# Expert weights as whole rows in one ring, low parts of dense weights in place, and a first gate chunk in pieces of 112, 8 and 8 partitions

## The chip, the cores and the metric

The kernel runs on one core of a Trainium2 chip. The metric is the device time of one execution in microseconds (us), as the median of several runs. Engines are called by their names in the profile: PE (TensorE), PEld (its weight load), DVE (VectorE), ACT (ScalarE), POOL (GpSimd), SP (SyncE, which here only issues transfers). Sixteen transfer engines move data between HBM and SBUF.

## What is computed

Two transformer layers on 256 tokens of width 1024, all in fp32. Layer 0 is windowed attention with sinks and a dense SwiGLU of hidden width 3584; layer 1 is a Mamba2 block and a mixture of eight SwiGLU experts of the same hidden width, two of them chosen per token. A final norm follows. The part that matters here:

```python
def swiglu(h, w_gu, w_down):
    g, u = jnp.split(h @ w_gu, 2, axis=-1)
    return (jax.nn.silu(g) * u) @ w_down

def moe_swiglu(h, w_router, w_gu, w_down):
    logits = (h @ w_router).astype(jnp.float32)
    top_v, top_i = lax.top_k(logits, TOP_K)
    gates = jax.nn.softmax(top_v, axis=-1)
    combine = jnp.sum(jax.nn.one_hot(top_i, N_EXPERTS) * gates[..., None], axis=-2)
    out = jnp.zeros_like(h)
    for e in range(N_EXPERTS):
        out = out + combine[..., e:e + 1] * swiglu(h, w_gu[e], w_down[e])
    return out
```

One expert has `w_gu` of 1024 x 7168 and `w_down` of 3584 x 1024, 44.04 MB; the eight have 352 MB. The dense weights ahead of them are some 90 MB.

## The kernel before

**Dense part.** Every dense weight passes through a list `stream` of 84 chunks of at most 128 x 2048 numbers (1 MB). A chunk n is loaded into slot n % 6 of `ring` (RING is 6), ACT copies it to `w_hi` (L504, three slots, SPLIT), rounded to the PE's faster format, and DVE writes the rest, ring minus `w_hi`, to `w_lo` (L1441, three slots of its own). PE then makes three products per piece: hi x hi, lo x hi, hi x lo (L797 to L799), and adds one to `chunk_used` when a chunk is done. ACT and DVE run up to three chunks ahead of PE. SP issues all 84 loads in order (L368), from the seventh on waiting for `lo_ready`: a ring slot is free as soon as DVE has written the low part of the chunk that was in it. The last eight chunks (from SO0 = 76, `ssm_w_out`) are the output product of the Mamba2 block; MOE0 = 84 is the end of the dense part.

**Experts.** Their weights are used as they are, in fp32, by PE as the moving operand, with 32 columns of tokens as weights and four quarters of the PE array side by side. A router sorts each expert's tokens into up to 96 rows; GROUPS gives each place p in the order of experts two groups of 32 rows or three: experts 1, 3 and 5 in the order have three, the other five have two. An expert has 46 chunks: gate, then up, for hidden columns of a first set (8 chunks each of 128 x 2048 numbers), gate and up for a second set (8 each of 128 x 1536), then 14 chunks of two down rows per partition (128 x 2048). For each gate or up chunk PE runs, per group, four matmuls of 512 or 384 columns (L1302); for each down chunk, per group, eight of 256 columns (L1318). In the trace each fp32 matmul stands as two records, with as many weight loads. ACT takes Silu of the gate sums (L757), DVE multiplies with up and transposes to `m_hT` (L1998, L2002); `rows_next` gathers the next expert's token rows (L1273), `rows_back` adds an expert's output to `h` (L1292).

**The experts' buffer.** It has 19 slots of 8 KB per partition: 15 lie over the dense ring, `w_lo`, `w_hi` and the `hT` buffers, two each are `e_late` and `e_top`. Chunk i goes to slot `SLOT_OF[i % 19]` (L268). SP issues these loads after all dense ones (L381): chunks 0 to 18 as soon as the dense work has freed their place, each later one when PE has used the chunk 19 before it.

**Order around the start of the experts.** PE's last output product is followed by the router: transposes of `h` (L812, L823), logits (L1223), sums and ranks on DVE, then `first_rows` (L1252), which gathers the first expert's 64 rows, copied to `xgT` by ACT in eight pieces (L740). PE starts the first expert's gate when the first four pieces are there. `gain_row` gets the second norm's gain from ACT's queue while the dense part still runs, and the final norm's gain at the start of the experts (L746).

**The end.** The last two down chunks are waited for together (`down((12, 13))`); then copies to `yg`, four matmuls back to token order (L1377), the residual add, the final norm and the store.

Of the kernel before, what the change touches and what calls it, by code (L numbers as in the profile page):

```python
# [71 lines left out]
BLOCKS = 4  # L72
SETS = ((0, 512), (4 * 512, 384))
# [4 lines left out]
LATE_AT = 32768  # L78
TOP_AT = 57856
KT = FF // P  # L80
LAYER_CHUNKS = 32 + KT // 2
ROUND_CHUNKS = E * LAYER_CHUNKS


def build(nc, x, positions, ln_mix, ln_ffn, ln_final, swa_w_qkv, swa_b_qkv, swa_sinks, swa_w_o,
# [11 lines left out]
    with ctx:  # L97
# [34 lines left out]
        def phase(**shapes):  # L132

            with ExitStack() as held:
                return [held.enter_context(nc.sbuf_tensor(name, [P, *s[0]], s[1], align_bytes=ALIGN))[:]
                        for name, s in shapes.items()]

        e_ring, = phase(e_ring=((CONTIGUOUS, SLOT), F32))
        ring = sb("ring", [P, RING, SLOT])
        w_lo = sb("w_lo", [P, SPLIT, SLOT], F32R)  # L140
        w_hi = sb("w_hi", [P, SPLIT, SLOT], F32R)


        decay_mov, decay_stat, after, ident_r = phase(
            decay_mov=((TT, REP, P), F32R), decay_stat=((2, 3, P), F32R), after=((P,), F32R), ident_r=((P,), F32R))
        hT, hT_hi, hT_lo = (sb(name, [P, KD, T], dt)[:] for name, dt in (("hT", F32), ("hT_hi", F32R), ("hT_lo", F32R)))
# [4 lines left out]

        def loads_until(n):

            return sum(16 * len(stream[m]) for m in range(n % RING, n + 1, RING))

        e_loaded = [(slot_loaded[SLOT_OF[r]], loads_until(MOE0 - RING + SLOT_OF[r])) if SLOT_OF[r] < RING else
                    (sem(f"e_loaded{r}"), 0) for r in range(ERING)]

        def loads_of(r):

            return len(range(r, ROUND_CHUNKS, ERING))

        def chunk(n, w):

            return tuple(v[:, n % SPLIT, 0:SLOT // w * w].rearrange("p (k n) -> p k n", n=w) for v in (w_hi, w_lo))
# [5 lines left out]
        tri = sb("tri", [P, P])  # L171
        tri_lt = sb("tri_lt", [P, P])
        ones = sb("ones", [P, P])
# [3 lines left out]
        cwT = sb("cwT", [P, CONV, CT])  # L177
# [12 lines left out]
        rt = sb("rt", [P, 16, TT * E])  # L190
        acol = dts[:, 10:12].rearrange("p a b -> p (a b)")
# [13 lines left out]
        rk = sb("rk", [P, 12, E])  # L205

# [19 lines left out]
        _, _, e_late = phase(  # L226
            under_z=((G, TT, 256), F32), under_yT=((KI, T), F32), e_late=((2, SLOT), F32))
        z, _, acc, Xdt, arg, yg_T, sq_acc, XC_last, U = phase(
            z=((G, TT, 256), F32), under_yT_lo=((KI, T), F32), acc=((4, T), F32),
            Xdt=((TT, REP * 64), F32), arg=((3, REP, P), F32), yg_T=((2, T), F32),  # L230
            sq_acc=((2, T), F32), XC_last=((4, T), F32), U=((4, T + 3), F32))
# [4 lines left out]
        _, e_top = phase(layers=((TOP_AT // 4,), F32), e_top=((2, SLOT), F32))  # L236
        _, dtw = phase(up_to_mask_pair=((TOP_AT // 4 + P,), F32), dtw=((KD, SH), F32))
# [5 lines left out]
        m_sg, m_hT, xgT, sel_first, logits_T, sel, shares_T, cmp8, slot_row, gate_row, second_share = phase(  # L243
            m_sg=((3, 512), F32), m_hT=((KT, CAP), F32), xgT=((KD, CAP), F32), sel_first=((TT, SMALL), F32),
# [19 lines left out]
        def inv_of(q):  # L264

            return st[:, q, 6:8]

        def e_slot(c):  # L268

            r = SLOT_OF[c % ERING]  # L270
            if r < CONTIGUOUS:
                return e_ring[:, r]
# [1111 lines left out]
        def _(dve):  # L1384
# [607 lines left out]
            def expert(it, p):  # L1992
# [18 lines left out]
                if p == 0:  # L2011
                    token_rows(it)
# [47 lines left out]
```

## Time and profile before

| | |
|---|---|
| median of 3 runs | 1381.46 us (1381.21 to 1382.87) |
| profiled execution, its own time | 1384.53 us |
| span of the profiled execution | 1382.8 us |
| PE busy | 1320.2 us (95%), 12866 matmul records and as many weight loads |
| DVE busy, ACT busy | 471.6 us (34%), 361.1 us (26%) |
| bytes moved, mean rate | 445.41 MB, 322 GB/s |
| granted PE clock, mean | 0.99 of 2.4 GHz |

The span runs from the first to the last instruction; the execution's own time has a little more around it. A busy PE here is not a PE at its peak: matmuls are pipelined, and a stretch in which it waits for a chunk can still look full. The share of the transfer engines and the GB/s per slice say more.

### The profile page before, as it was taken

Reading aid. Unit: us, or ns where it says so; the run is one execution under the profiler, and the core shown is the slowest. Engines: PE = TensorE matmul, PEld = TensorE weight load, DVE = VectorE, ACT = ScalarE, POOL = GpSimd, SP = SyncE. Lnnn points to the kernel's source line nnn. Section 1 sums busy time; section 2 is a strip of 40 time slices with the busy share of each in tenths; the row PEclk is TensorE's granted clock in tenths of the full one; section 3 lists DMA queues with packets and bytes.
Section 4 is the critical chain, followed back from the end, with each engine's and each line's share of the span. In section 5 each row is a group of like instructions: output and inputs, shape, how many; then the busy total and the mean of one; then the engine's idle time right before and its main releaser. Section 6 shows DMA issues by size and latency. Waiting matters only on the chain.

```text
span 1382.8 us, 29468 instructions
## 1 busy us (share of the span) xinstructions
PE 1320.2 (95%) x12866; PEld 804.5 (58%) x12866; DVE 471.6 (34%) x756; ACT 361.1 (26%) x524; POOL 37.7 (3%) x62
## 2 busy tenths in 40 slices
PE   9999999999999999999999998999988999988885
PEld 8678888887899987454345353345343345343242
DVE  7775555446689983320200200200200200200102
ACT  6754444335578853200000000000000000000001
POOL 1000000000002221000000000000000000000000
PEclk9999999999999999999999999999999999999997
DMA  9446555564644449899999999999999999999992
GB/s 351 135 153 213 183 184 182 184 203 130 201 134 126 150 183 369 350 424 425 425 425 424 424 424 425 424 425 425 423 426 425 423 425 424 425 425 426 421 424 116
DMA packets 112593, 445.41 MB, mean 322 GB/s; under 512 B 10400, under 2 KB 36272, under 8 KB 81744
## 3 DMA queue, kind: packets, MB, share of 16 engines
q1 hardware_dynamic: 109216, 440.44, 80.3%
q10 hardware_dynamic: 2912, 2.36, 0.5%
q8 instruction: 102, 1.67, 0.4%
q0 software_dynamic: 336, 0.71, 0.2%
q14 instruction: 27, 0.22, 0.0%
HBM read 442.43 MB, written 1.05 MB: 321 GB/s over the span
## 4 chain that ended last, share of the span: by engine, by line
PE 67%; SPq 14%; DMA 10%; DVE 4%; issue 2%; ACT 2%; DVEq 1%; ACTq 0%
PE bank L1302 22%; SPq L381 14%; PE bank L797 10%; PE bank L799 10%; PE bank L798 10%; PE bank L1318 9%; DMA e_ring<-moe_w_down_in 4%; DMA e_late<-moe_w_down_in 2%; DMA e_top<-moe_w_down_in 2%; DMA e_ring<-moe_w_gu_in 2%; PE bank L1292 1%; DVE w_lo L1441 1%; PE bank L1273 1%; ACT w_hi L504 1%; DVE acc L1777 1%
## 5 line engine op out<-in xcount | busy, mean ns | idle before, releaser
L1302 PE MATMUL bank<-e_ring,xgT 128*32 128x512 f32 (+1 forms) x3840 | 375.6, 540 | 8.8 <-DMA e_ring<-moe_w_gu_in 8.8
L1302 PEld LDWEIGHTS bank<-e_ring,xgT 128*32 128x32 f32 x3840 | 122.3, 110 | 251.8 <-issue 221.8
L1441 DVE TENSOR_TENSOR w_lo<-ring,w_hi 128x2048 fp32r<-128x2048 f32 (+1 forms) x84 | 191.8, 2288 | 108.3 <-ACT w_hi L504 108.0
L1318 PE MATMUL bank<-e_ring,m_hT 128*32 128x256 f32 x3344 | 194.6, 388 | 23.8 <-DMA e_ring<-moe_w_down_in 17.9
L504 ACT ACTIVATE w_hi<-ring 128x2048 fp32r<-128x2048 f32 (+1 forms) x84 | 158.9, 1894 | 127.5 <-PE bank L799 119.6
L1318 PEld LDWEIGHTS bank<-e_ring,m_hT 128*32 128x32 f32 x3344 | 111.8, 112 | 101.0 <-issue 28.9
L797 PE MATMUL bank<-w_hi,hT_hi 128*128 128x512 f32 (+1 forms) x336 | 130.7, 389 | 1.9 <-DVE w_lo L1441 1.9
L1998 DVE TENSOR_TENSOR m_sg<-m_sg,bank 128x512 f32<-128x512 f32 (+1 forms) x38 | 21.6, 617 | 321.8 <-PE bank L1302 321.8
L799 PE MATMUL bank<-w_hi,hT_lo 128*128 128x512 f32 (+1 forms) x336 | 129.2, 385 | 0.0
L798 PE MATMUL bank<-w_lo,hT_hi 128*128 128x512 f32 (+1 forms) x336 | 129.1, 384 | 0.0
L757 ACT ACTIVATE m_sg<-bank 128x512 f32<-128x512 f32 (+1 forms) x38 | 18.3, 543 | 374.1 <-PE bank L1302 374.1
L2022 DVE COPY yg<-bank 32x256 f32<-32x256 f32 x38 | 15.8, 415 | 274.9 <-PE bank L1318 274.3
L797 PE MATMUL bank<-hT_hi,w_hi 128*128 128x256 f32 x256 | 73.1, 286 | 0.9 <-DVE w_lo L1441 0.9
L798 PE MATMUL bank<-hT_lo,w_hi 128*128 128x256 f32 x256 | 72.4, 283 | 0.0
L799 PE MATMUL bank<-hT_hi,w_lo 128*128 128x256 f32 x256 | 72.4, 283 | 0.0
L797 PEld LDWEIGHTS bank<-w_hi,hT_hi 128*128 128x128 f32 x336 | 63.1, 188 | 15.0 <-DVE w_lo L1441 2.5
L799 PEld LDWEIGHTS bank<-w_hi,hT_lo 128*128 128x128 f32 x336 | 63.1, 188 | 12.7
L798 PEld LDWEIGHTS bank<-w_lo,hT_hi 128*128 128x128 f32 x336 | 63.2, 188 | 12.1
L778 ACT ACTIVATE yg<-bank 32x256 f32<-32x256 f32 x38 | 14.3, 378 | 183.3 <-PE bank L1318 182.9
L767 ACT ACTIVATE xgT<-bank 128x256 f32<-128x256 f32 (+1 forms) x16 | 6.8, 424 | 205.1 <-PE bank L1273 205.1
L1990 DVE TENSOR_TENSOR h<-h,bank 128x512 f32<-128x512 f32 x32 | 22.0, 688 | 108.2 <-PE bank L1292 107.5
L1302 PE MATMUL bank<-e_late,xgT 128*32 128x512 f32 (+1 forms) x512 | 53.4, 542 | 1.6 <-DMA e_late<-moe_w_gu_in 1.6
(358 smaller groups left out, 1427.2 us busy)
## 6 DMA issues: line engine op xcount, KB each, us to landing
e_ring<-moe_w_gu_in SPq DMA_DIRECT2D x100, 1024.0 KB, 26.4
e_ring<-moe_w_down_in SPq DMA_DIRECT2D x88, 1024.0 KB, 24.5
e_ring<-moe_w_gu_in SPq DMA_DIRECT2D x101, 768.0 KB, 22.2
ring<-ffn_w_gu_in SPq DMA_DIRECT2D x28, 1024.0 KB, 5.1
ring<-ffn_w_down_in SPq DMA_DIRECT2D x14, 1024.0 KB, 4.9
e_top<-moe_w_gu_in SPq DMA_DIRECT2D x14, 1024.0 KB, 27.2
e_late<-moe_w_gu_in SPq DMA_DIRECT2D x14, 1024.0 KB, 26.9
e_top<-moe_w_down_in SPq DMA_DIRECT2D x12, 1024.0 KB, 24.4
```

What stands on the lines that cost most here:

```text
L381: sp.dma_start(dst, src).then_inc(e_loaded[i % ERING][0], 16)
L504: act.activation(w_hi[:, m % SPLIT, 0:w], ring[:, m % RING, 0:w], ACT.Copy).then_inc(hi_ready, 1)
L757: ins = act.activation(m_sg[:, b, 0:w], bank[GATE[b]][:, 0:w], ACT.Silu)
L797: pe.matmul(o, stat[0], mov[0], start=start, stop=False)
L798: pe.matmul(o, stat[0], mov[1], start=False, stop=False)
L799: return pe.matmul(o, stat[1], mov[0], start=False, stop=stop)
L1302: ins = pe.matmul(bank[banks[b]][quad_of(q), 0:w].rearrange("p (m v) -> p m v", v=P // 2), xgT[:, k, quad_of(b)], columns_of(e_slot(p * LA ...
L1318: ins = pe.matmul(bank[DOWN[b]][quad_of(q), 0:256], m_hT[:, 2 * c + k, rows], wv[:, columns], start=(c == 0 and k == 0), stop=(c == KT // ...
L1441: dve.tensor_tensor(w_lo[:, m % SPLIT, 0:w], ring[:, m % RING, 0:w], w_hi[:, m % SPLIT, 0:w].bitcast(F32), ALU.subtract).then_inc(lo_ready, 1)
L1990: dve.tensor_tensor(hh, hh, bank[(2 * n + t) if p == E - 1 else DOWN[n]][:], ALU.add).then_inc(h_added, 1)
L1998: ins = dve.tensor_tensor(m_sg[:, b, 0:w], m_sg[:, b, 0:w], bank[UP[b]][:, 0:w], ALU.mult)
L2022: dve.tensor_copy(yg[down_at(p, b, q)], bank[DOWN[b]][quad_of(q), 0:256]).then_inc(y_dve, 1)
```

## The change

- One ring of 12 x 14336 bytes per partition (`e_ring`, 168 KB) takes the place of the 19 slots. An expert now has 23 chunks: 8 gate chunks and 8 up chunks, each of 128 whole half-rows of `w_gu` (3584 numbers, 14336 bytes), and 7 down chunks of four rows per partition (4096 numbers, 16384 bytes). Chunks lie one behind the other in the ring; `expert_ring` works out each chunk's place and the last older chunk that lies on it or is 13 before it (`E_FREES`).
- The room comes from `w_lo`: it now lies on `ring`, so DVE writes the low part over the chunk itself. A ring slot is then free only when PE has used the chunk, and dense loads wait for `chunk_used` instead of `lo_ready`.
- SP issues dense loads only up to SO0. The eight loads of `ssm_w_out` are issued by ACT, in `ahead`, three chunks before the chunk that ACT splits.
- The first gate chunk of each expert is loaded as three transfers, of partitions 0 to 111, 112 to 119 and 120 to 127.
- Gate and up of both sets run together on each chunk (`hidden_banks`), in up to six PSUM banks; up starts over the same banks, each waiting for its Silu. The down product takes matmuls of 512 columns for the first two groups (`down_at`), of 256 for the third. `rows_next` moves ahead of all down chunks. `yg` and the final gain lie on `m_sg`, several small buffers share room.
- The second norm's gain is loaded by ACT after the dense part and the logits; the final gain in the last expert. PE starts the first expert when all eight pieces of `xgT` are there.

```diff
-CONTIGUOUS = 15
-SLOT_OF = (17, 18, 13, 14, 15, 0, 1, 2, 3, 4, 5, 16, 6, 7, 8, 9, 10, 11, 12)
-ERING = len(SLOT_OF)
-LAYER_CHUNKS = 32 + KT // 2
+GU_CHUNKS = 2 * KD
+DOWN_ROWS = 4
+LAYER_CHUNKS = GU_CHUNKS + KT // DOWN_ROWS
+FIRST_LAP = (2, 3, 4, 5, 6, 7, 8, 1, 9, 10, 11, 0)
+LANES = len(FIRST_LAP) + 1
+E_AT = 25600
+PARTS = (slice(0, 112), slice(112, 120), slice(120, 128))
+
+def chunk_size(i):
+    return FF if i % LAYER_CHUNKS < GU_CHUNKS else DOWN_ROWS * D
+
+def expert_ring():
+    places, at, size = [], FIRST_LAP[0] * FF, len(FIRST_LAP) * FF
+    for i in range(ROUND_CHUNKS):
+        if i < len(FIRST_LAP):
+            places.append(FIRST_LAP[i] * FF)
+            continue
+        at = at if at + chunk_size(i) <= size else 0
+        places.append(at)
+        at += chunk_size(i)
+    frees = [max([i - LANES] + [j for j in range(i) if places[j] < places[i] + chunk_size(i)
+                                and places[i] < places[j] + chunk_size(j)]) for i in range(ROUND_CHUNKS)]
+    return places, frees
...
-            for n, pieces in enumerate(stream):
+            for n in range(SO0):
...
                 if n >= RING:
-                    sp.wait_ge(lo_ready, n - RING + 1)
+                    sp.wait_ge(chunk_used, n - RING + 1)
+                dense_load(sp, n)
...
-                sp.dma_start(dst, src).then_inc(e_loaded[i % ERING][0], 16)
+                for part in parts_of(i):
+                    sp.dma_start(e_slot(i)[part], src[part]).then_inc(e_loaded[i % LANES], 16)
...
                 sp.wait_ge(round_free, it + 1)
                 sp.wait_ge(c_dt_parts, 4)
-                for i in range(2):
+                for i in range(3):
                     expert_load(0, i)
                 sp.wait_ge(chunk_used, SO0)
-                for i in range(2, 4):
-                    expert_load(0, i)
+                expert_load(0, 3)
+                sp.wait_ge(c_abx, G)
+                sp.wait_ge(chunk_used, MOE0 - 5)
+                expert_load(0, 4)
+                sp.wait_ge(chunk_used, MOE0 - 4)
+                expert_load(0, 5)
+                sp.wait_ge(chunk_used, MOE0 - 2)
+                expert_load(0, 6)
                 sp.wait_ge(c_y, G)
-                expert_load(0, 4)
-                for r in range(RING):
-                    sp.wait_ge(lo_ready, MOE0 + r - RING + 1)
-                    expert_load(0, 5 + r)
                 sp.wait_ge(c_yThi, KI)
                 sp.wait_ge(c_yTsb, KI)
                 sp.wait_ge(c_norm, 1)
-                expert_load(0, 5 + RING)
-                for r in range(2 * SPLIT):
-                    sp.wait_ge(chunk_used, MOE0 + r % SPLIT - SPLIT + 1)
-                    expert_load(0, 6 + RING + r)
-                sp.wait_ge(r_mm, 4)
-                expert_load(0, ERING - 1)
+                expert_load(0, 7)
+                sp.wait_ge(chunk_used, MOE0)
+                for i in range(8, len(FIRST_LAP)):
+                    expert_load(0, i)
...
-                        sp.wait_ge(chunk_used, it * ROUND_CHUNKS + (MOE0 + i - ERING + 1))
+                        sp.wait_ge(chunk_used, it * ROUND_CHUNKS + (MOE0 + E_FREES[i] + 1))
                         expert_load(e, i)
...
                     if m >= SPLIT:
                         act.wait_ge(chunk_used, m - SPLIT + 1)
+                    if SO0 <= m + RING - SPLIT < MOE0:
+                        dense_load(act, m + RING - SPLIT)
...
-                    dve.tensor_tensor(w_lo[:, m % SPLIT, 0:w], ring[:, m % RING, 0:w],
+                    dve.tensor_tensor(w_lo[:, m % RING, 0:w], ring[:, m % RING, 0:w],
                                       w_hi[:, m % SPLIT, 0:w].bitcast(F32), ALU.subtract).then_inc(lo_ready, 1)
...
+        def down_at(b, q):
+
+            if b == 0:
+                return quad_of(q // 2), slice(q % 2 * 512, (q % 2 + 1) * 512)
+            return quad_of(2), slice(q * 256, (q + 1) * 256)
...
-                if k in (0, 2, 5, 7):
+                if k in (0, 3, 7):
                     ins.then_inc(first_mm, 1)
...
             act.wait_ge(r_mm, 4)
             act.activation(logits_T, bank[0][0:96 + E, 0:T], ACT.Copy).then_inc(r_sb, 1)
+            act.wait_ge(chunk_used, MOE0)
+            act.dma_start(ffn_gain, ln_ffn[1].partition_broadcast(P)).then_inc(ffn_gain_loaded, 16)
             square(3, 1)
...
+                pe.wait_ge(xg_sb, it * (2 * E) + (2 * p + 2))
                 for k in range(KD):
-                    if k % 4 == 0:
-                        pe.wait_ge(xg_sb, it * (2 * E) + (2 * p + k // 4 + 1))
```

How the loads stand on SP's queue between the last dense loads and the first expert's later chunks, before (a row is a run of like loads; in brackets the semaphores that its first waits for):

```order
L368 DMA ring<-ssm_w_out_in 128x2x1024 [waits lo_ready] x8
...
L381 DMA e_top<-moe_w_gu_in 128x2048 [waits c_dt_parts,round_free]
L381 DMA e_top<-moe_w_gu_in 128x2048
L381 DMA e_ring<-moe_w_gu_in 128x2048 [waits chunk_used]
L381 DMA e_ring<-moe_w_gu_in 128x2048
L381 DMA e_late<-moe_w_gu_in 128x2048 [waits c_y]
L381 DMA e_ring<-moe_w_gu_in 128x2048 [waits lo_ready] x6
L381 DMA e_late<-moe_w_gu_in 128x2048 [waits c_norm,c_yTsb,c_yThi]
L381 DMA e_ring<-moe_w_gu_in 128x2048 [waits chunk_used] x4
L381 DMA e_ring<-moe_w_gu_in 128x1536 [waits chunk_used] x2
L381 DMA e_ring<-moe_w_gu_in 128x1536 [waits r_mm]
```

And on the same queue after the change, behind the last `ssm_w_in` load; `c_dt_parts` is raised early in the Mamba2 block:

```order
L166 DMA ring<-ssm_w_in_in 128x4x256 [waits chunk_used]
L166 DMA ring<-ssm_w_in_in 128x4x128 x2
...
L433 DMA e_ring<-moe_w_gu_in 112x3584 [waits c_dt_parts,round_free]
L433 DMA e_ring<-moe_w_gu_in 8x3584 x2
L433 DMA e_ring<-moe_w_gu_in 128x3584 x2
L433 DMA e_ring<-moe_w_gu_in 128x3584 [waits chunk_used]
L433 DMA e_ring<-moe_w_gu_in 128x3584 [waits chunk_used,c_abx]
L433 DMA e_ring<-moe_w_gu_in 128x3584 [waits chunk_used] x2
L433 DMA e_ring<-moe_w_gu_in 128x3584 [waits c_yTsb,c_norm,c_yThi,c_y]
L433 DMA e_ring<-moe_w_gu_in 128x3584 [waits chunk_used]
L433 DMA e_ring<-moe_w_gu_in 128x3584 x3
```

The eight `ssm_w_out` loads have left this queue (they stand on ACT's now), twelve expert chunks of 3584 columns stand where nineteen of 2048 or 1536 stood, and the first is three transfers.

PE's rows of the first expert's down product, before, from its first chunk on (a chunk is 128 x 2048 numbers; one row per matmul, two records each in the trace):

```order
L1318 MATMUL bank<-e_ring,m_hT 32x256 [waits e_loaded14,e_loaded13,m_T]
L1318 MATMUL bank<-e_ring,m_hT 32x256 x31
L1318 MATMUL bank<-e_ring,m_hT 32x256 [waits e_loaded15]
L1318 MATMUL bank<-e_ring,m_hT 32x256 x15
L1318 MATMUL bank<-e_ring,m_hT 32x256 [waits e_loaded16]
L1318 MATMUL bank<-e_ring,m_hT 32x256 x15
```

The same place after the change, where a chunk is 128 x 4096 numbers:

```order
L1374 MATMUL bank<-e_ring,m_hT 32x512 [waits e_loaded3,m_T,rows_held]
L1374 MATMUL bank<-e_ring,m_hT 32x512 x15
L1374 MATMUL bank<-e_ring,m_hT 32x512 [waits e_loaded4]
L1374 MATMUL bank<-e_ring,m_hT 32x512 x15
L1374 MATMUL bank<-e_ring,m_hT 32x512 [waits e_loaded5]
L1374 MATMUL bank<-e_ring,m_hT 32x512 x15
```

A chunk of twice the size has as many matmuls, each of twice the columns.

## Rows read from the trace of the kernel before

**Rows 1.** The page: span, busy TensorE, GB/s in 40 slices of 34.6 us.

```profile
span 1382.8 us, 29468 instructions
...
PE 1320.2 (95%) x12866; PEld 804.5 (58%) x12866; DVE 471.6 (34%) x756; ACT 361.1 (26%) x524; POOL 37.7 (3%) x62
...
GB/s 351 135 153 213 183 184 182 184 203 130 201 134 126 150 183 369 350 424 425 425 425 424 424 424 425 424 425 425 423 426 425 423 425 424 425 425 426 421 424 116
```

**Rows 2.** Chain of waits, experts' start: start us, us, engine, tile, line, records.

```profile
547.44 1.42 DVE h L1841 x2
...
560.82 27.60 PE bank L1302 x256
...
590.41 20.78 PE bank L1302 x256
611.18 6.91 PE bank L1318 x128
...
621.83 17.40 PE bank L1318 x320
...
639.24 12.87 PE bank L1302 x120
...
715.37 10.36 PE bank L1318 x192
...
729.45 26.04 PE bank L1318 x480
```

**Rows 3.** Chain of waits, the end.

```profile
1335.62 28.38 DMA e_ring<-moe_w_down_in
...
1364.13 6.01 PE bank L1318 x64
```

**Rows 4.** Windows at the end: stretch, length, busy us by engine, clock, DMA share, GB/s.

```profile
1340.00:1348.00 8.00, 8.00 (x116) 6.14 (x112) 0.00 (x0) 0.77 (x2) 0.00 (x0) 1.00 1.01 425
1348.00:1352.00 4.00, 4.00 (x84) 2.42 (x76) 0.00 (x0) 0.00 (x0) 0.00 (x0) 1.00 0.64 264
...
1356.00:1360.00 4.00, 3.32 (x60) 1.50 (x52) 0.00 (x0) 0.00 (x0) 0.00 (x0) 1.00 0.49 205
1360.00:1364.00 4.00, 0.00 (x0) 0.00 (x0) 0.00 (x0) 0.00 (x0) 0.00 (x0) 0.77 0.15 61
```

**Rows 5.** The page's DMA queues: packets, MB, share of 16 engines.

```profile
q8 instruction: 102, 1.67, 0.4%
```

**Rows 6.** Timeline of SP's queue: start us, us, line, transfer, count.

```profile
439.50 51.23 SPq L368 DMA_DIRECT2D ring<-ssm_w_out_in  x8
...
535.92 15.69 SPq L381 DMA_DIRECT2D e_ring<-moe_w_gu_in  x7
562.74 2.05 SPq L381 DMA_DIRECT2D e_top<-moe_w_gu_in  x2
```

**Rows 7.** A window of the dense part's end, columns as in rows 4.

```profile
439.00:491.00 52.00, 52.00 (x422) 48.20 (x421) 47.55 (x76) 46.05 (x68) 14.15 (x7) 1.00 0.40 139
```

**Rows 8.** Timeline of ScalarE at the start of the experts.

```profile
560.86 0.52 ACT L740 ACTIVATE xgT<-bank,vT 128x64 f32<-128x64 f32 x2 [0.17 <-PE bank L1252]
...
564.98 0.35 ACTq L746 DMA_DIRECT2D gain_row<-ln_final_in  x1
```

**Rows 9.** Windows whose weight rows are 6144 bytes (672, 778) or 8192 bytes (700).

```profile
672.00:688.00 16.00, 16.00 (x164) 5.20 (x160) 3.34 (x6) 0.00 (x0) 0.00 (x0) 1.00 1.01 422
778.00:794.00 16.00, 16.00 (x180) 5.57 (x176) 4.84 (x12) 0.00 (x0) 0.00 (x0) 1.00 1.02 423
700.00:760.00 60.00, 60.00 (x940) 32.92 (x936) 5.47 (x12) 4.29 (x11) 0.00 (x0) 1.00 1.01 425
```

**Rows 10.** DMA issues (us to landing), SP's timeline, waits (us, times, longest).

```profile
ring<-ffn_w_gu_in SPq DMA_DIRECT2D x28, 1024.0 KB, 5.1
...
93.33 102.28 SPq L368 DMA_DIRECT2D ring<-ffn_w_gu_in  x20
...
ACT w_hi L504 <- PE bank L799: 119.6, 38, 3.7
```

More of the change, by code:

```diff
@@ L170, in build @@
         ident = sb("ident", [P, P])
-        tri = sb("tri", [P, P])
-        tri_lt = sb("tri_lt", [P, P])
-        ones = sb("ones", [P, P])
+        masks = sb("masks", [P, 4, P])
+        tri, tri_lt, ones = (masks[:, i] for i in range(3))
+        cwT = masks[:, 3].rearrange("p (j c) -> p j c", j=CONV)
+        gate_row = masks[:, 0:4].rearrange("p (i a) n -> p i (a n)", i=2)
         jlt = sb("jlt", [P, E, E])
@@ L205, in build, with phase @@
         rk = sb("rk", [P, 12, E])
+        def phase(at=0, **shapes):
+            with ExitStack() as held:
+                if at:
+                    held.enter_context(nc.sbuf_tensor(f"below_{next(iter(shapes))}", [P, at // 4], F32, align_bytes=32))
+                return [held.enter_context(nc.sbuf_tensor(name, [P, *s[0]], s[1], align_bytes=32))[:]
+                        for name, s in shapes.items()]
+        e_ring, = phase(E_AT, e_ring=((len(FIRST_LAP) * FF,), F32))
+        hT_hi, hT_lo, hT, ring, w_hi = phase(
+            HT_AT, hT_hi=((KD, T), F32R), hT_lo=((KD, T), F32R), hT=((KD, T), F32), ring=((RING, SLOT), F32),
+            w_hi=((SPLIT, SLOT), F32R))
+        _, _, decay_mov, decay_stat, after, ident_r, w_lo = phase(
+            HT_AT, under_hT_hi=((KD, T), F32), under_hT_lo=((KD, T), F32), decay_mov=((TT, REP, P), F32R),
+            decay_stat=((2, 3, P), F32R), after=((P,), F32R), ident_r=((P,), F32R), w_lo=((RING, SLOT), F32R))
         qkv, kd, qT, kT, vmid, prob, pT, oT_hi, bias_q1, mask_pair = phase(
@@ L777, in expert @@
                     for q in (2, 3):
-                        act.activation(yg[down_at(p, b, q)], bank[DOWN[b]][quad_of(q), 0:256], ACT.Copy
-                                       ).then_inc(y_act, 1)
+                        rows_at, columns = down_at(b, q)
+                        act.activation(yg[rows_at, columns], bank[DOWN[b]][quad_of(q), 0:columns.stop - columns.start],
+                                       ACT.Copy).then_inc(y_act, 1)
             with act.Fori(0, rounds) as it:
@@ L1295, in rows_back, with up_or_gate @@
                         ins.then_inc(back_mm, 1)
-                def up_or_gate(c, s, banks):
-                    w, k = SETS[s][1], c % 8
+                def up_or_gate(c, passed, free=None):
+                    k, at = c % KD, hidden_banks(p)
                     have_e(c)
-                    for b in range(groups):
+                    for i, (s, b) in enumerate(at):
+                        if free and k == 0:
+                            pe.wait_ge(free, it * banks_before(E) + (banks_before(p) + i + 1))
@@ new lines, in down @@
+                def down(c):
+                    have_e(GU_CHUNKS + c)
+                    last = c == KT // DOWN_ROWS - 1
+                    for b in range(groups - 1):
+                        for r in range(DOWN_ROWS):
+                            wv = e_slot(p * LAYER_CHUNKS + GU_CHUNKS + c)[:, r * D:(r + 1) * D]
+                            for q in range(4):
+                                rows, columns = down_at(b, q)
+                                ins = pe.matmul(bank[DOWN[b]][quad_of(q), 0:columns.stop - columns.start],
+                                                m_hT[:, DOWN_ROWS * c + r, rows], wv[:, columns],
+                                                start=(c == 0 and r == 0), stop=(last and r == DOWN_ROWS - 1),
+                                                tile_position=(0, q * QUAD))
+                        if last and b < groups - 2:
```

324 lines of the change are left out of this document (150 added, 174 removed).

## Prediction

> **What bounds the kernel now.** The page's GB/s line comes first [rows 1]: from about slice 17 (588 us) to slice 38 the core moves 424 to 425 GB/s and nothing varies; before that it moves 130 to 200. One expert's weights are 44.04 MB (1024 x 7168 and 3584 x 1024 numbers of 4 bytes), so 103.6 us at 425 GB/s. The chain of waits gives TensorE's side [rows 2]: an expert with two groups of 32 rows runs from 560.82 to 639.24 us, 78.4 us, one with three from 639.24 to 755.49, 116.2 us. Five of the first and three of the second make some 745 us against 829 us of transfers. So the experts wait for weights, and the end is (when the steady stream starts) + (bytes left) / (rate) + (what follows the last landing). A faster engine buys nothing there.
>
> Two things about the end count. The chain closes with a weight transfer of 28.38 us that lands at 1364, then 6.01 us of down matmuls, then the close [rows 3]. In the windows just before it [rows 4] the transfer engines are all busy until 1348 (share 1.01) and then half busy (0.64, then 0.49 until 1360): about half of the 16 engines are done some 12 us before the others, and the chain hangs on the late half. The only other steady traffic is TensorE's instruction queue, q8: 102 packets of 16 KB, 0.4% of 16 engines' span [rows 5], which is 88 us of engine time, 0.87 us a packet. TensorE's 2 x 12866 instructions [rows 1] make 252 a packet. The experts have 4864 matmul records at L1302 (512 in a two-group expert), 4256 at L1318 (448 and 672) [rows 2] and some 500 for moving rows, a weight load with each: 19240 instructions, 76 packets, 66 us. Spread over eight engines that is 8 us of the 12 us; I take it as the cause, at 12 / 76 = 0.16 us of lag a packet.
>
> The SP queue's timeline shows the start [rows 6]. SP issues in order, and the eight ssm_w_out loads stand ahead of the expert loads, each waiting for a w_lo; so the first expert load goes out at 491 (439.50 + 51.23). By 551.6 nineteen are issued, 16 of 1.049 MB and 3 of 0.786 MB: 19.1 MB. The next waits until TensorE has used chunk 0, at 562.74. From 439 to 491 the transfer engines are busy 0.40 of the time [rows 7].
>
> **The change, part by part.**
>
> *First lap.* Twelve whole-row chunks of 1.835 MB fit, 22.0 MB, where 19.1 MB did. Dense loads from SO0 on move to ACT's queue, so SP reaches the first three expert chunks right behind the last ssm_w_in load, near 440 to 450, in a stretch whose transfer engines are mostly idle [rows 7]; chunks 3 to 7 (4.3 us each) are let go one by one by 535 and can land by 545. The last four are released by the last dense product, at 547.4 [rows 2], and need 17.3 us and some 2 us of landing: about 566.5. What takes the gain back is that the first refill comes later. Before, the experts began at 560.82, with half of xgT copied; now all eight copies are waited for, and four of them follow the last row matmul: 4 x 0.26 us from 560.86 [rows 8]. ACT also issues the ln_ffn load ahead of the Square on the router's path, 0.35 us [rows 8]. So the start is 562.3. The first chunk is then a whole row, (27.60 + 20.78) / 16 = 3.0 us instead of 1.7 [rows 2], and frees at 565.3, 2.6 us later than 562.7. Gain: 2.9 MB / 425 GB/s = 6.8 us, less 2.6, is 4.2 us. Bounds: 0 if the lap is not full by then, 6.8 if the later start costs nothing.
>
> *Fewer, longer packets.* Stretches with rows of 6144 bytes alone run at 422 and 423 GB/s, stretches with rows of 8192 alone at 425 [rows 9]. Per engine that is 16 x 6144 / 422.5 = 232.7 ns and 16 x 8192 / 425 = 308.4 ns. A fixed cost f is 4 x 232.7 - 3 x 308.4 = 5.6 ns; with the rounding of the rows 3 to 8. I take 5. An expert has 16 x 8 x 2 + 14 x 8 = 368 packets per engine now, and 16 x 8 + 7 x 8 = 184 after: 1472 fewer, of which some 93% fall behind the first lap. 1370 x 5 ns = 6.9 us (4 to 11).
>
> *Fewer down matmuls.* 512 columns for 256: a two-group expert goes from 448 to 224 matmul records, a three-group one from 672 to 448. Their time is the same (128 of the old in 6.91 us [rows 2]; half as many, twice as wide), so TensorE gains nothing, but 2 x 1792 instructions go, 14 packets of q8: 14 x 0.16 = 2.2 us off the late half by the lag, 1.5 by 0.87 us over eight engines. I take 2.0.
>
> *112, 8 and 8 partitions.* 112 rows are 7 for each engine; two pieces of 8 rows can't reach sixteen engines with whole rows. If each goes one row to an engine of the same eight, those get 9 rows and the others 7. A row is 14336 bytes, 16 x 14336 / 425 = 0.54 us. Seven experts behind the first lap: one half gets 3.8 us more, the other 3.8 less. The lag of 12 - 2 us leaves room, so if the late half is relieved the end comes 3.8 us sooner; if it is loaded, 3.8 us later. No row tells which half: between two equal signs I take relief, and the other is the first rival with a chance not much smaller. The Trainium skill (DMA: Bandwidth & Descriptors, "Why a DMA increments its semaphore by 16 and not by 1") says that such a load uses the largest number of engines up to 16 that divides its rows, and the lowest-numbered ones: eight, the same for both pieces. No run here shows a load of 8 rows, nor the numbers of the late engines.
>
> *Tail.* The last two chunks were waited for together, and after about 4 idle us the granted clock was down to 0.77 of 2.4 GHz [rows 4]: 64 matmuls took 6.01 us [rows 3], where 128 take 6.91 at full clock [rows 2]. One 2 MB chunk has the same work behind a shorter wait. The gain is 0 to 2.5 us, less 0.5 for copies of 512 columns at the end; I take 1.0.
>
> *What costs nothing, and under what cover.* In-place low parts keep a ring slot until TensorE has used it, two to three chunks longer. FFN loads go out every 5.1 us (20 in 102.28), a load lands in 5.1 us, and ACT's w_hi in the dense part waits for TensorE in 38 cases, 119.6 us [rows 10]. A load will go out six chunks ahead, and w_hi wants it three ahead: some 15 us for 5 us. Without that cover each of 70 chunks would wait. ACT's eight dense loads cost 0.35 us each on an engine three chunks ahead. The new waits between gate and up are per bank, and a bank's Silu runs under the other banks' matmuls; hidden products after up run under the 3.7 us of gathering rows. A microsecond or two per expert would be hidden again, since TensorE has 80 us to spare.
>
> Sum: 4.2 + 6.9 + 2.0 + 3.8 + 1.0 = 17.9 us. The profiled execution took 1384.53 us, with a span of 1382.8 [rows 1]; it would take 1366.6. It stands 3.1 us above the median of the runs, so the median goes from 1381.46 to 1363.5.
>
> **Rivals.**
> 1. *The pieces load the late half.* The 3.8 us change sign: 1371.1. For it: nothing in the trace numbers the engines.
> 2. *The pieces change nothing*, spread over all engines: 1367.3. The Trainium skill (DMA: Bandwidth & Descriptors, "Rules for kernel authors") advises against splitting one load by partitions, since both parts spray over all 16 engines; by that the split gives nothing. No run here shows it.
> 3. *Long rows are cut into 8 KB.* Then 14336 is 8192 + 6144 as now and 16384 two of 8192; the 6.9 us go: 1370.4. No load here has longer rows; q8's packets of 16 KB [rows 5] speak against.
> 4. *A piece goes over one or two engines: slower.* One engine would get 15 rows more per expert, 7 x 15 x 0.54 = 56.7 us; even from the early half, about 6 us ahead by then, the end moves 50 us: 1414. With two engines it is 7 more rows, 26.5 us, 1384; with four 1369. The turn lies near 6.4 extra rows. Against it: every load here with 128 rows keeps all sixteen engines at share 1.01, so rows are dealt out widely.
> 5. *The dense part is held up* by loads that wait longer or share the engines with expert chunks: every microsecond there moves the end one, 1365 to 1383. Against it: the cover above.
>
> **How the numbers follow.** Main case 0.45; rivals in order 0.32, 0.07, 0.06, 0.05, 0.05. The main case alone spans 1358 to 1368 by its bounds. A range from 1357 to 1374 takes in rivals 1 to 3 and leaves out 4, most of 5 and the far edges, some 0.18. A measurement here can tell 0.2% (2.8 us) from no change. Faster: 0.45 + 0.32 + 0.07 + 0.06 and most of 5, 0.93; same 0.02; slower 0.05.
>
> **What would show it.** The first expert load on SP near 440 to 450 and twelve chunks landed by about 567; the first expert matmul near 562; the steady stream 1 to 2% above 425 GB/s; some 88 q8 packets; the half-busy stretch at the end cut from 12 to about 2 us (main), 10 (rival 2) or 18 (rival 1); a last landing near 1347. Wrong: SP or ACT waiting for dense loads in 90 to 540 us, the transfer share falling below 1 inside the experts, or one engine alone busy at the end.

## The result, and the profile after

The changed kernel takes 1461.18 us (median of 4 runs, 1457.42 to 1473.51), where the kernel before takes 1382.16 beside it: a ratio of 1.0587, 95% interval 1.0534 to 1.064. It is 5.9% slower; the forecast was 1363.5 and faster.

The page of the changed kernel, with the line of q8 (a slice is 36.5 us):

```profile
span 1459.5 us, 25232 instructions
...
PE 1332.4 (91%) x11074; PEld 744.5 (51%) x11074; DVE 483.0 (33%) x740; ACT 361.0 (25%) x508; POOL 37.7 (3%) x62
...
GB/s 315 117 163 183 187 188 174 201 173 173 174 143 257 150 260 399 426 361 425 419 344 425 426 301 425 427 282 425 427 285 406 426 306 373 427 360 316 425 422 83
...
q8 instruction: 87, 1.43, 0.4%
```

Where the kernel before holds mostly 424 to 425 to the end [rows 1], this one falls to some 280 to 360 in every third slice or so, seven times: once an expert behind the first. Between the dips it runs as fast as before. Windows across the first dip and in two later ones show what kind of dip it is (columns as in rows 4):

```profile
612.00:618.00 6.00, 6.00 (x57) 4.20 (x52) 4.75 (x7) 0.98 (x2) 0.00 (x0) 1.00 1.02 431
...
624.00:630.00 6.00, 6.00 (x60) 1.82 (x56) 0.00 (x0) 0.00 (x0) 0.00 (x0) 1.00 0.99 199
...
950.00:980.00 30.00, 28.95 (x368) 11.65 (x360) 2.20 (x4) 1.94 (x4) 0.00 (x0) 1.00 1.01 252
1300.00:1340.00 40.00, 23.77 (x160) 5.58 (x160) 1.36 (x2) 1.18 (x2) 0.00 (x0) 0.81 1.01 266
```

The share of the transfer engines stays at 1.0 while the GB/s halve. So no engine waits for an issue or for a place in the ring; each row takes about twice as long (14336 bytes mostly 0.8 to 1.3 us for 0.54). A dip begins when the first gate chunk of an expert is transferred, and lasts 12, 22, 24, 28, 33, 37 and 39 us by the packets of over 0.65 us, 195 us in all. What they cost is read from the mean rate of the whole stretch:

```profile
606.00:1420.00 814.00, 715.79 (x7208) 253.06 (x7200) 104.01 (x180) 37.31 (x72) 0.00 (x0) 0.97 1.01 384
```

At 426 GB/s, the rate between the dips, the same bytes need 80 us less. Half of the 195 us would be 97, which is also the gap between forecast and result (1461.2 - 1363.5), but that match is chance: the gap holds, besides the dips, an uneven end, the 3.8 us that the pieces were to gain, and a second fault that has nothing to do with them (all below).

TensorE's waits, by tile loaded: us in total, times, longest.

```profile
PE bank L1358 <- DMA e_ring<-moe_w_gu_in: 61.4, 43, 5.7
PE bank L1374 <- DMA e_ring<-moe_w_down_in: 42.8, 21, 5.7
```

SP's queue and the window of [rows 7], then the chain at the start of the experts:

```profile
441.08 133.75 SPq L433 DMA_DIRECT2D e_ring<-moe_w_gu_in  x18
```

```profile
439.00:491.00 52.00, 52.00 (x423) 48.24 (x422) 47.50 (x76) 45.85 (x67) 14.35 (x7) 1.00 0.79 248
```

```profile
562.21 24.26 PE bank L1358 x256
...
588.46 24.19 PE bank L1358 x256
```

The early part went as forecast: the first expert load leaves at 441.08 (440 to 450), and the first expert matmul starts at 562.21 (562.3), against 560.82 in [rows 2].

### The profile page after: what moved, and what is told of

It reads as the page before. It is cut to its first block, busy times and chain, and to the rows that moved or that the text cites. A ratio compares the mean times of both kernels' runs of the same rounds, so it can differ in the third digit from the quotient of the medians.

```text
span 1459.5 us, 25232 instructions
## 1 busy us (share of the span) xinstructions
PE 1332.4 (91%) x11074; PEld 744.5 (51%) x11074; DVE 483.0 (33%) x740; ACT 361.0 (25%) x508; POOL 37.7 (3%) x62
## 4 chain that ended last, share of the span: by engine, by line
PE 68%; DMA 23%; DVE 4%; another core or an unknown queue 2%; ACT 1%; DVEq 1%; SPq 1%; issue 1%; ACTq 0%
PE bank L1358 22%; DMA e_ring<-moe_w_down_in 13%; PE bank L1374 11%; DMA e_ring<-moe_w_gu_in 9%; PE bank L851 9%; PE bank L853 9%; PE bank L852 9%; DVE w_lo L1487 1%; PE bank L1345 1%; PE bank L1326 1%; ACT w_hi L558 1%; SPq L433 1%; DVE acc L1823 1%; PE bank L1216 1%
## 5 line engine op out<-in xcount | busy, mean ns | idle before, releaser
L1358 PE MATMUL bank<-e_ring,xgT 128*32 128x512 f32 (+1 forms) x4864 | 475.4, 545 | 63.8 <-DMA e_ring<-moe_w_gu_in 61.4
L1358 PEld LDWEIGHTS bank<-e_ring,xgT 128*32 128x32 f32 x4864 | 156.7, 111 | 382.4 <-issue 309.4
L1374 PE MATMUL bank<-e_ring,m_hT 128*32 128x512 f32 (+1 forms) x2464 | 248.3, 560 | 42.8 <-DMA e_ring<-moe_w_down_in 42.8
L1374 PEld LDWEIGHTS bank<-e_ring,m_hT 128*32 128x32 f32 x2464 | 79.9, 114 | 205.8 <-issue 138.2
L2071 DVE COPY m_sg<-bank 32x512 f32<-32x512 f32 (+1 forms) x22 | 13.4, 609 | 277.3 <-PE bank L1374 276.9
L832 ACT ACTIVATE m_sg<-bank 32x512 f32<-32x512 f32 (+1 forms) x22 | 11.7, 533 | 284.5 <-PE bank L1374 284.2
L851 PEld LDWEIGHTS bank<-hT_hi,w_hi 128*128 128x128 f32 x256 | 48.8, 191 | 1.2 <-DVE w_lo L1487 1.2
```

Of the source, the lines that this page charges most:

```text
L851: pe.matmul(o, stat[0], mov[0], start=start, stop=False)
L1358: ins = pe.matmul(hidden_bank(s, b)[quad_of(q)].rearrange("p (m v) -> p m v", v=STRIP), xgT[:, k, quad_of(b)], columns_of(e_slot(p * LAYER ...
L1374: ins = pe.matmul(bank[DOWN[b]][quad_of(q), 0:columns.stop - columns.start], m_hT[:, DOWN_ROWS * c + r, rows], wv[:, columns], start=(c == ...
```

## The experiments

**Which edit, and does it lie in the row counts?** Four kernels run together, each the changed kernel with one line edited.

```diff
-PARTS = (slice(0, 112), slice(112, 120), slice(120, 128))
+PARTS = (slice(0, 128),)                        # whole chunk
+PARTS = (slice(0, 112), slice(112, 128))        # 112 and 16
+PARTS = (slice(0, 64), slice(64, 128))          # 64 and 64
# one expert:
-            return PARTS if i % LAYER_CHUNKS == 0 else (slice(0, P),)
+            return PARTS if i == 4 * LAYER_CHUNKS else (slice(0, P),)
```

> The changed kernel with its first gate chunk loaded whole (128 partitions in one load). In the trace of the changed kernel seven stretches, one behind each first gate chunk, move about half of 425 GB/s: 12, 22, 24, 28, 33, 37 and 39 us, 195 us in all, which is some 97 us of lost transfer time, just what separates 1461 from the forecast. Theory A (a load over fewer than 128 partitions makes the engines slow one another) and theory B (the two loads of 8 rows give some engines more rows, and the spread between the engines does the harm) both expect the seven stretches gone and 1362 to 1372 us, by the prediction's own sum without the pieces 1367. Theory C (the ring's order, its rows of 14336 and 16384 bytes, or its refills do it) expects 1440 us or more.

Measured: 1374.55 us, 0.9936 of before (0.9919 to 0.9952). The dips are gone; its page:

```profile
GB/s 334 97 161 194 182 194 184 185 184 176 172 173 158 239 158 251 411 424 425 425 427 425 425 426 424 425 428 425 426 426 426 425 426 426 425 427 425 426 427 145
```

Theory C falls: the pieces alone cost 86.6 us (1461.18 - 1374.55; about 90 by the two ratios). But 1374.6 lies beyond the 1362 to 1372 of A and B; some 7 us more are missing from the prediction's sum.

> The first gate chunk in two loads, of 112 and of 16 partitions: every engine gets 7 rows and 1 row, so all have eight. Theory B expects no slow stretch, no spread, and the time of the kernel with whole chunks, 1362 to 1372 us. Theory A expects slow rows in the load of 112 all the same, at least 8 rows at 0.95 us for 0.54 us in each of seven experts, 23 us, so 1388 us or more; and stretches of about one length, since no engine falls behind another: 1388 to 1410 us.

Measured: 1453.3 us, 1.0502 (1.0459 to 1.0544). Each of the two loads ends in sixteen updates of its semaphore, so all sixteen engines took part in both, and with an even deal every engine has eight rows; 79 of the 87 us stay lost. Theory B falls as the main cause. Theory A's figure was too low too: the stretches grow (12, 18, 20, 24, 25, 30, 31 us), though no engine should have more rows than another. The load of 112 is slow itself: the first dip begins at 619.9 us, nothing of the split chunk has landed by 626.9, and in between the rate is already about half:

```profile
621.00:627.00 6.00, 6.00 (x60) 1.82 (x56) 0.00 (x0) 0.00 (x0) 0.00 (x0) 1.00 1.05 236
```

> The first gate chunk in two loads of 64 partitions: every engine gets 4 rows and 4 rows. Theory B expects the time of the kernel with whole chunks, 1362 to 1372 us, as every engine has eight rows. Theory A expects the two loads to be slow: at 0.95 us a row 3.3 us lost in each of seven experts, 1390 us, and more if more engines meet. The Trainium skill (SBUF — State Buffer, Door 1: The DMA port swizzle) says that 64 partitions reach only half of the ports through which transfers enter SBUF; by that both loads run at half speed, and about 4.3 us are lost an expert, an estimate of 1397 us.

Measured: 1447.33 us, 1.0489 (1.0426 to 1.0552), 73 us above the whole chunk. The sign is A's, the size more than twice the 30 us of the estimate: the stretches (12 to 28 us) are longer than the split chunk itself. The four runs lie far apart, from 1435.33 to 1457.79 us, so the 73 is good to some 12 us either way; the traced one is the fastest, 61 us above.

> Pieces of 112, 8 and 8 partitions in one expert only, the fifth in order. In the changed kernel the first slow stretch behind the start lasts 12 us, later ones up to 39 us. If each stretch stands for itself and the growth comes from a spread between the engines that is carried on from piece to piece, one stretch of about 12 us remains here, 6 us lost: 1373 us if the kernel with whole chunks takes 1367. If the place in the run makes the length (the fifth stretch was 33 us), 16 us are lost: 1383.

Measured: 1385.96 us, 1.0019 (1.0007 to 1.0031), so 11.4 us lost for one split, with a stretch of 27.5 us. The place in the run makes most of the length, since no split came before this one.

**DRAM side or SBUF side?** Four more: the pieces in the kernel before, two ways to change one side of the transfer alone, and a split by columns.

```diff
# the kernel before (semaphore counts follow)
-                sp.dma_start(dst, src).then_inc(e_loaded[i % ERING][0], 16)
+                for part in parts_of(i):
+                    sp.dma_start(dst[part], src[part]).then_inc(e_loaded[i % ERING][0], 16)
# the changed kernel, even and odd
+PARTS = (slice(0, 128, 2), slice(1, 128, 2))
# source stride, with PARTS = (slice(0, 128),)
+                if c == 0:
+                    src = moe_w_gu[0, e][0:P // 2].rearrange("r (h n) -> (r h) n", h=2)
# columns, every chunk
+            return (slice(0, 2048), slice(2048, chunk_size(i)))
-                    sp.dma_start(e_slot(i)[part], src[part]).then_inc(e_loaded[i % LANES], 16)
+                    sp.dma_start(e_slot(i)[:, part], src[:, part]).then_inc(e_loaded[i % LANES], 16)
```

> The kernel before, with the first gate chunk of each expert (rows of 8192 bytes there) loaded in pieces of 112, 8 and 8 partitions and nothing else of the change. Splits of the changed kernel's chunk by partitions cost 11 us for one expert and 73 to 87 us for all. Theory A (the split by partitions alone is to blame): the stretch is its own rows plus the spread between the engines; with rows of 8192 for 14336 bytes the own part is 0.57 of it, so some 5 to 10 us an expert, 35 to 70 us in seven, 1418 to 1453 us. If the long rows or the new ring order are needed for the harm, it stays within 10 us of 1383.

Measured: 1435.12 us, 1.0376 (1.0353 to 1.0398). The pieces harm the old kernel as well, by 52 us; neither the long rows nor the new ring are needed.

> The first gate chunk in two loads of 64 partitions again, but the even ones and then the odd ones, where the run before it had the lower and the upper half (1447 us). Each engine gets 4 and 4 rows as there. If the engines hold each other up where they enter SBUF, because 64 neighbouring partitions are reached by half of the ways in, every second partition reaches all of them, and the kernel comes to that with whole chunks, 1374.6 us (1372 to 1385). If it is the count of loads, of rows per engine, or anything that a load of 64 rows does by itself, it stays at 1435 to 1460. The Trainium skill (SBUF — State Buffer, Door 1: The DMA port swizzle) gives the map by which partitions 0 to 63 reach eight of sixteen ports and the even partitions of all 128 reach sixteen; by that the first.

Measured: 1375.17 us, 0.9939 (0.9922 to 0.9955): nothing is lost. Two loads of 64 rows, four rows per engine each, as in the halves that cost 73 us; only the choice of partitions differs, and with it which weight rows a load reads; the next run changes the rows alone. The same six us in the lower-and-upper run and in the even-and-odd run:

```profile
624.00:630.00 6.00, 6.00 (x60) 1.82 (x56) 0.00 (x0) 0.00 (x0) 0.00 (x0) 1.00 1.01 227
```

```profile
624.00:630.00 6.00, 6.00 (x60) 1.82 (x56) 0.00 (x0) 0.00 (x0) 0.00 (x0) 1.00 1.01 428
```

The engines are busy all the time in both, and move 227 and 428 GB/s.

> The first gate chunk whole, over 128 partitions, but read from 128 half rows that follow one another in DRAM (64 rows of the weights, gate and up halves in turn), so that what is computed is other than the reference there. Eight rows of an engine then span 8 x 14336 bytes of DRAM, the same 114688 bytes as four rows (4 x 28672) in a load of 64 partitions. If the slow stretches come from how the engines' addresses lie in DRAM, they appear here: 1430 us or more. If they come from the SBUF side, none do, and the time is that with whole chunks, 1374.6 us, within 3.

Measured: 1374.62 us, 0.9932 (0.9916 to 0.9949), that of the whole chunk. Where the rows come from in DRAM does not matter in this form; other patterns on that side were not tried.

> No pieces by partitions, but every expert chunk in two loads by columns: rows of 8192 and 6144 bytes for gate and up, of 8192 and 8192 for down, the packets of the kernel before. All 128 partitions are in every load, so theory A expects no slow stretch. It prices the term on longer packets: the prediction said 6.9 us (4 to 11), so 1379 to 1386 us. The packets' own times in the runs so far say less: 308.4 + 234.0 = 542.4 ns for two packets against 541.0 for one of 14336, and 616.8 against 616.2 for 16384, in all (128 x 1.4 + 56 x 0.6) x 7 = 1.5 us, so 1375 to 1378 us.

Measured: 1388.22 us, 1.0033 (1.0022 to 1.0045). No dips, as A says, but 13.7 us above the whole chunk, twice the prediction's term and many times the 1.5 us from the packets' times. (That figure took 308.4 and 234.0 ns; the means in the kernel before are 310.1 and 234.9, which make it some 5 us, still far too little.) The column run has the packet lengths of the kernel before, and moves 418 GB/s from 700 to 760 us, where that has 425 [rows 9]: a packet of the same size takes 3 to 5 ns more in the new ring.

```profile
700.00:760.00 60.00, 60.00 (x700) 25.01 (x696) 11.21 (x16) 2.70 (x6) 0.00 (x0) 1.00 1.01 418
```

That pointed to an edit that the prediction had not weighed, in the function that lays out the buffers:

```diff
-                return [held.enter_context(nc.sbuf_tensor(name, [P, *s[0]], s[1], align_bytes=ALIGN))[:]
+                return [held.enter_context(nc.sbuf_tensor(name, [P, *s[0]], s[1], align_bytes=32))[:]
```

`ALIGN` is 512. The new ring begins at byte 57280 of each partition, 192 past a multiple of 256; the old one began at 2560, which is 5 x 512.

**The ring's start, and the spread.** The ring is moved down by 448 bytes, with whole chunks and with the column split; and the pieces stand in one expert alone, early or late.

```diff
-        align = ALIGN if math.prod(shape[1:]) >= ALIGN // 4 else 32
+        align = ALIGN if math.prod(shape[1:]) >= ALIGN // 4 and name != "decay_of" else 32
         rk = sb("rk", [P, 12, E])
+        sb("pad", [P, 8])
# one expert, p = 1 or p = 7
+            return PARTS if i == p * LAYER_CHUNKS else (slice(0, P),)
```

> Whole chunks, and the expert ring moved down by 448 bytes, so that it begins at byte 56832 of a partition, a multiple of 512, as that of the kernel before does (2560); in the changed kernel it begins at 57280, which is no multiple of 256. A row of 14336 bytes took 541.0 ns on average with whole chunks, one of 16384 616.2; the kernel before took 234.9 for 6144 and 310.1 for 8192, so 545.0 and 620.2 for the same bytes. The column run took 238.2 and 315.1 in the new ring for the packets that cost 234.9 and 310.1 in the old one, some 4 ns a packet more. If the start of the ring is the reason, each packet gets 3 to 4 ns shorter: (128 + 56) x 7 x 3.5 = 4.5 us, 1370 us (1367 to 1372). If not, 1374.6 as with whole chunks.

Measured: 1367.68 us, 0.9891 (0.9875 to 0.9906), 6.9 us less than with whole chunks alone, and the fastest kernel here. Its page:

```profile
span 1366.2 us, 25174 instructions
...
GB/s 334 98 158 191 181 193 183 184 201 160 182 162 153 250 149 275 381 424 430 428 429 429 429 429 429 429 429 428 429 430 429 428 430 428 429 431 428 430 429 163
```

428 to 431 GB/s where the ring at 57280 has mostly 425 to 426. A row of 14336 bytes takes 536.5 ns for 541.0, one of 16384 612.6 for 616.2. The edit moves all that `phase` lays out, the dense ring too, but the first expert matmul stays at 562.0 us, so the gain lies in the experts.

> The column run (all chunks in two loads by columns, 1388.2 us) with the ring moved in the same way. With the run that only moves the ring this is the prediction's term on longer packets with all else equal: by its 5 ns for each of some 1290 packets more and 9 ns for each of 161 semaphore packets more, 8 us above that run; with 368 packets an expert at 4 ns the move should give some 10 us, 1378. If the start of the ring does nothing, it stays at 1388, 13.6 us above.

Measured: 1375.79 us, 0.9947 (0.9933 to 0.996), so 8.1 us above the aligned kernel. That is the worth of long rows, and of half as many loads, with all else equal.

> Pieces of 112, 8 and 8 partitions in the second expert in order only. A rule that fits the runs so far: while any engine is at a split row, all move at half speed, so the stretch is 8 rows at half speed (8.6 us) and twice the spread between the first and the last engine, and the loss is half the stretch: 4.3 us and the spread. The landings of the kernel with whole chunks are 2.5 us apart near 616 us: 6.8 us lost, 1381.4. If each split costs the same wherever it is, 11.4 us as in the fifth expert: 1386.

Measured: 1380.6 us, 0.9982 (0.9973 to 0.9991): 6.0 us lost, stretch 11.2 us.

> The same in the last expert in order only. By the rule of half the stretch, the landings of the kernel with whole chunks are 12.5 us apart near 1286 us: 16.8 us lost, 1391.4. If each split costs the same wherever it is: 1386.

Measured: 1388.22 us, 1.0038 (1.0024 to 1.0051): 13.7 us lost, stretch 28.3 us from 1239, where the landings of a load are 11.8 us apart rather than the 12.5 that the expectation took from 1286. The three single splits cost 6.0, 11.4 and 13.7 us against 6.8, 11.5 and 16.1 by the rule. One price for all is ruled out. The rule was made with the fifth expert's run at hand, so the other two test it: it is 0.8 us too high in the early one and 2.4 in the last. The lengths of the stretches fit it less well: 13.6, 23.0 and 32.2 us by the rule, 11.2, 27.5 and 28.3 measured.

**Which partitions.** Two more loads by stride, on the aligned kernel.

```diff
+PARTS = tuple(slice(j, 128, 4) for j in range(4))    # every fourth
+PARTS = tuple(slice(j, 128, 8) for j in range(8))    # every eighth
```

> The aligned kernel (1367.7 us) with the first gate chunk in four loads, each of every fourth partition. If what counts is how many ways into SBUF one load reaches, by runs of four neighbouring partitions that share one, each load still reaches all of them with two rows, and nothing is lost: 1367 to 1371 us. If a load with few rows is slow by itself and the even and odd halves only just escaped, there are stretches at half speed, a loss of 70 us or so: above 1400.

Measured: 1369.13 us, 0.9896 (0.988 to 0.9913), 1.5 us above the aligned kernel (0.7 by the ratios).

> The same in eight loads, each of every eighth partition. If runs of four neighbouring partitions share a way in, these loads miss every other run and reach only half of the ways: slow stretches as with the lower and upper halves, some 73 us above the aligned kernel, 1430 to 1450. If spreading rows evenly over the 128 partitions is enough, or the count of rows is what matters, it goes with the run of every fourth partition, whatever that shows. The Trainium skill (SBUF — State Buffer, Door 1: The DMA port swizzle) maps partitions 0, 8, 16 and 24 of each 32 to four of eight clusters of ports, so half of the sixteen; by that the first.

Measured: 1445.12 us, 1.0429 (1.0383 to 1.0474), 77 us above it. The dips are back at the same places; its page:

```profile
GB/s 318 118 154 196 176 188 186 182 201 163 187 118 270 168 222 365 425 356 429 430 332 428 431 323 429 429 303 429 429 313 398 430 348 353 429 390 306 430 429 115
```

Rows spread evenly over all partitions are not enough, and neither is it the number of loads: four are nearly free and eight cost as much as two halves.

## Why the prediction was wrong

*112, 8 and 8 partitions: the step that failed.* The prediction gave it 3.8 us of gain; it costs 86.6. It asked only how many rows each engine gets, and gave a slower kernel 0.05, by rows piled on one or two engines alone. What counts in these runs is which partitions a load covers: whole, even and odd, or every fourth are free or nearly so, and halves, 112 with 16, or every eighth halve the rate of all sixteen engines. The halves and the stride runs fit one map: runs of four neighbouring partitions share a way into SBUF, every fourth partition touches each run, every eighth skips every other run. The Trainium skill (SBUF — State Buffer, "Door 1: The DMA port swizzle") has this map: sixteen ports, a run of four partitions on one port, partitions 0 to 63 on eight of them. The trace agrees, 227 GB/s with halves against 428 with even and odd. But the map alone does not explain 112 with 16: by it, partitions 0 to 111 lie on all sixteen ports, and yet that load is slow itself. How many ports a load reaches can't be all that counts, then; how its rows are dealt to engines may be the rest, and stays open for a load of 112. That the engines meet at the ports is inferred from these rates; no view shows a port.

*Why so much, and growing.* A split chunk at half speed costs its own 4.3 us once more, 30 us in seven experts. The rest comes from the spread. The sixteen landings of one load are 2.5 us apart near 616 us and 13 near 1342 in the kernel with whole chunks. A rule that comes near: while one engine is still or already at the split rows, all of them are slow, whatever they load. The stretch is then the chunk's own 8.6 us and twice the spread, and half of it is lost. Over the spreads at the seven places (2.5, 4.1, 5.6, 7.2, 8.7, 10.3 and 11.8 us) that makes 30 + 50 = 80 us, where halves lose 73, 112 with 16 lose 79 and the kernel itself 87. The last two differ by the row counts, and by splitting the last 16 partitions once more; 8 us lie between them, with intervals that touch. The traces put most of the 8 at the end: there the changed kernel runs on with two engines alone, sixteen times 0.12, and what the shares lack to 1 before the last landing adds up to 14 us, against 8 with 112 and 16. Why two engines, and not the eight that the uneven rows would leave behind, is open.

```profile
1420.00:1430.00 10.00, 6.45 (x60) 1.88 (x64) 0.00 (x0) 0.00 (x0) 0.00 (x0) 1.00 0.60 253
1430.00:1442.00 12.00, 8.24 (x76) 2.19 (x72) 0.00 (x0) 0.00 (x0) 0.00 (x0) 1.00 0.12 48
```

The rule overstates the pieces in the kernel before, which lose 52 us with a spread that is no smaller; why is open. One sign of being wrong that the prediction named did not come: the transfer share stayed at 1.0 inside the experts, because slow engines count as busy.

*An edit that was not in the sum.* The prediction put the ring's new start at nothing, without a word; at byte 57280 in place of 56832 it takes 6.9 us (6.2 by the ratios). The packets' times account for 128 x 7 x 4.5 + 56 x 7 x 3.6 ns = 5.4 us of it. The Trainium skill (DMA: Bandwidth & Descriptors, "How a descriptor splits into AXI transactions") says, of what is fetched, that a descriptor that starts off a 256-byte boundary costs extra beats, by an estimate 6 on the 448 of such a row, 1.3%; the trace shows 0.8%, 541.0 against 536.5 ns, where the start is off on the side that is written. No run tries a start in between, so which multiple is needed is not shown.

*Fewer, longer packets.* Right: forecast 6.9 us (4 to 11), measured 8.1 with the ring at 56832. At 57280, where it stands in the changed kernel, the longer rows' gain and the loss by the start nearly cancel: mostly 425 to 426 GB/s with whole chunks, 424 to 425 before.

*First lap, fewer down matmuls, tail.* Forecast 4.2, 2.0 and 1.0, together 7.2 us. The aligned column run has the packet lengths of the kernel before, so it shows the three together: 0.9947 of 1382.43 is 7.3 us (5.5 to 9.3). How it falls to the three, the traces show only roughly. From 620 us on the kernel before moves 313.08 MB and the aligned one 311.09, 2.0 MB or 4.7 us at 425 GB/s; but the aligned column run moves 312.09, 1.0 MB or 2.3 us, so the first lap gains 2.3 to 4.7. The tail, from the last landing to the end of the span, was 1382.8 - 1364.0 = 18.8 us and is 17.6 in the aligned kernel:

```profile
1299.72 48.86 DMA e_ring<-moe_w_down_in
...
1348.62 3.68 PE bank L1375 x32
```

The late half is still there, from about 1337 to 1349 us, but shorter. With the line of the kernel before that [rows 4] leaves out, and then those of the aligned kernel:

```profile
1352.00:1356.00 4.00, 3.25 (x60) 1.52 (x56) 0.00 (x0) 0.00 (x0) 0.00 (x0) 1.00 0.54 229
```

```profile
1326.00:1334.00 8.00, 4.93 (x44) 1.07 (x36) 0.00 (x0) 0.00 (x0) 0.00 (x0) 1.00 1.01 432
1334.00:1338.00 4.00, 3.64 (x32) 0.94 (x32) 0.00 (x0) 0.00 (x0) 0.00 (x0) 1.00 0.90 385
1338.00:1342.00 4.00, 2.95 (x28) 1.12 (x32) 0.00 (x0) 0.00 (x0) 0.00 (x0) 1.00 0.54 229
1342.00:1346.00 4.00, 2.88 (x32) 0.70 (x28) 0.00 (x0) 0.00 (x0) 0.00 (x0) 1.00 0.50 209
1346.00:1350.00 4.00, 2.82 (x32) 0.72 (x28) 0.00 (x0) 0.00 (x0) 0.00 (x0) 1.00 0.22 94
```

What the shares lack to 1 adds up, until the last landing, to 8.7 us before and 6.0 in the aligned kernel. These 2.7 us stand against the 2.0 that the prediction gave to fewer down matmuls. q8 has 87 packets (forecast 88), but that its packets make the late half is not shown: no run changes them alone.

So the sum without the pieces, 1381.46 - 14.1 = 1367.4 us, is what the kernel reaches once both faults are out: 1367.68. That it fits so closely is partly luck, since single terms are off by one or two us each way.

*The rivals.* The fourth had the right sign, and the end above has its look, but its mechanism (rows piled on one or two engines) is refuted: by 112 with 16, and by the semaphore updates below, eight for a piece of 8 rows. Rival 2 lacked the price, and so did the rule cited for it (the Trainium skill, DMA: Bandwidth & Descriptors, "Rules for kernel authors"), that both halves of a split load spray over all sixteen engines and so nothing is won: the lower and upper halves do use all engines, at half speed. The other rule that the prediction cited (the Trainium skill, DMA: Bandwidth & Descriptors, "Why a DMA increments its semaphore by 16 and not by 1", eight engines for 8 rows) agrees with the trace of the changed kernel: the three loads of a first gate chunk make 34 semaphore updates, two of them at once behind the issue and 32 with the data, 16 for the 112 rows and eight for each piece. Nothing speaks for rivals 3 and 5: the longer rows keep their length as packets, and the first expert matmul is on time.

## What to carry to other kernels

A load that must be split under a saturated stream is split by every second or every fourth partition, not into ranges like those tried here. A transfer share of 1.0 with halved GB/s says that each row takes longer, not that an engine waits: look at which partitions a load covers before the row counts. And where a change touches an allocator's alignment, compare the starts of the buffers that transfers write, before and after, before anything else is costed.

## What was not expected of the hardware

One split chunk in a stream of whole ones slows every engine, about as long as any is at it: 28.3 us for a chunk that takes 4.3. The spread between engines grows by about 1.5 us in 100 us under a stream of equal loads, so the same split costs 6.0 us early and 13.7 late. And a ring that begins at byte 57280 and not at 56832 costs 4.5 ns on each row of 14336 bytes.
